# A router's expert inputs split before the norm's rsqrt is known, the rsqrt applied per token slot, and token counts in one fp32r pass

## The chip, the core and the metric

One core of one Trainium2 chip runs the whole program. A core has TensorE (PE, matmuls, with PEld for its weight loads), VectorE (DVE), ScalarE (ACT), GpSimd (POOL) and SyncE (SP, which issues most DMAs). They run side by side and wait for one another by semaphores. The metric is the device time of one execution in microseconds.

## The reference, cut to what matters

Two transformer blocks run one after the other over 256 tokens of width 1024, in float32, with two layers each. The second layer of the second block ends in a mixture of experts, and this is the part that the change touches:

```python
h = rmsnorm(x, g_ffn[l])                      # x * rsqrt(mean(x*x) + 1e-6) * g
logits = h @ w_router                         # 256 x 8
top_val, top_idx = lax.top_k(logits, 2)
top_w = jax.nn.softmax(top_val, axis=-1)
combine = sum(one_hot(top_idx, 8) * top_w)
for e in range(8):                            # width 1408
    g, u = jnp.split(h @ w_gu_e[e], 2, axis=-1)
    out += combine[:, e:e+1] * ((jax.nn.silu(g) * u) @ w_dn_e[e])
```

## The kernel before, in words

Every large product is done in three passes of TensorE's fp32r format: each operand is split into a high part (a copy rounded to fp32r, made by ScalarE) and a low part (the remainder, made by VectorE), and high x high, high x low and low x high are summed in PSUM. Weights come as pieces of up to 1 MB. SyncE loads them into a ring of six raw buffers (`RAW`), ScalarE writes the high part and VectorE the remainder (`rest`, line 1306) into a ring of three (`SPLIT`), and a raw buffer is free for the next load when the remainder is done.

There is no planner. Each engine has its program written out in order, in one function for each engine, and the order of the lines is the order of the work.

The layer's last norm is number 7 (`LAST_NORM`). Each 128 x 512 quarter of x is finished by an addition out of PSUM on VectorE (`add_to_x`, line 1452), then TensorE turns it (`turn_quarter`), ScalarE or VectorE stores the turned quarter (lines 727 and 2057), and ScalarE squares and sums it (`norm_squares`, line 739). VectorE adds the sums (`norm_sums`, lines 1351 and 1355), ScalarE takes Ln and Exp (lines 752 and 754) and VectorE refines the rsqrt (`refine_rows`, lines 1363 to 1367). TensorE multiplies the turned x, with the gain in the router's weights, by the router's weights (`router_products`); the logits are turned back (`turn_small`) and VectorE multiplies them by the rsqrt (line 2073). Comparisons of all pairs of the eight logits (lines 2079 to 2084) give the two chosen experts of each token. Three fp32 matmuls (lines 3014 to 3017), with a triangle of ones and with ones, count for each token how many earlier ones chose the same expert: this is the token's slot. VectorE then writes selection matrices (`pick`, line 2095).

All of the program's engines read the largest count and branch. With at most 128 tokens for every expert (the branch that runs here) the tokens of an expert are gathered into 128 slots by matmuls with the selection matrix (`gather_first`, line 3145, and `gather`), two experts at a time. They read x times the gain (`times_gain`, line 1961, on VectorE), times the rsqrt, split in high (`rows_high`, line 1173, ScalarE) and low (`rows_low`, line 2063, VectorE), in four chunks of 128 x 512. ScalarE and VectorE split the gathered tokens again (lines 678 and 2163). Then `few_tokens` runs for each expert: gate and up products in six blocks, ScalarE's silu of the gate (line 1230), VectorE's product with the up value (line 2175), a turn, another split, the down product, and a scatter back to x.

Where TensorE has to wait in the router, `keep_busy` (line 2368) gives it matmuls whose result nobody reads. GpSimd has nothing to do in the router; after it, it copies the turned selections and token weights of the next expert (lines 655 and 658).

Of the kernel before, what the change touches and what calls it, by code (L numbers as in the profile page):

```python
# [10 lines left out]
P = 128  # L11
S = 256
# [159 lines left out]
def program(nc, ctx, a, consts, out):  # L172
# [65 lines left out]
    stack = sb("stacked_identities", [P, H], F32R)  # L238
    most = sb("most_tokens", [1, 1], I32)
    wcur = sb("token_weights_now", [P, 2, TT])  # L240
    silu_table = sb("silu_table", [1, 1])
# [169 lines left out]
    def rs_bank(n):  # L411
        return psum[5 if n == 5 else 1 if n in LATE else 6 if n else 4][:, S:2 * S]
    rs_row = rb_rows[:, 0, :]
    q_trig = ta[:, 4608:4608 + 4 * TT * (ROPE // 2)].rearrange("p (i t d) -> p i t d", i=4, t=TT)
# [167 lines left out]
    def _(pool):  # L582
# [67 lines left out]
        pool.dma_start(gain_rows, a["g_ffn_2"][1:2, :].to_broadcast([P, D])).then_inc(small_in, 16)  # L650
        pool.wait_ge(r_most, 1)
# [19 lines left out]
    def _(act):  # L671
# [51 lines left out]
        def store_turned(i):  # L723
# [269 lines left out]
        for l in range(2):  # L993
# [173 lines left out]
            else:  # L1167
                norm_squares(LAST_NORM)
                act.wait_ge(rs_done, LAST_NORM + 1)
                def rows_high(i):  # L1170
                    t, half = ROW_CHUNKS[i]
                    act.wait_ge(xg_ready, i + 1)
                    copy(row_chunk(hn_hi, t, half), row_chunk(nat, t, half), scale=stat[:, 1, t:t + 1]).then_inc(hn_high, 1)
                for i in range(3):
                    rows_high(i)
# [5 lines left out]
                rows_high(3)  # L1181
# [38 lines left out]
                def few_tokens(it, i, last):  # L1220
# [73 lines left out]
    def _(dve):  # L1294
# [487 lines left out]
        for l in range(2):  # L1782
# [271 lines left out]
            else:  # L2054
                norm_sums()
                dve.wait_ge(h_turned, 4 * LAST_NORM + 4)
                V.tensor_copy(x_turned[:, 1, 1, :, :], last_turned_bank(1, 1)[:, :].rearrange("p (k n) -> p k n", n=P)) \
                    .then_inc(xt_out_v, 1)
                refine_rows(rs_done, whole=True)
                def rows_low(i):  # L2060
                    t, half = ROW_CHUNKS[i]
                    dve.wait_ge(hn_high, i + 1)
# [1178 lines left out]
```

## Time and profile before

| | |
|---|---|
| three runs, median (lowest to highest) | 1666.01 us (1665.6 to 1668.48) |
| the profiled execution | 1667.36 us, span 1665.5 us |
| PE busy | 1632.2 us (98%), 9480 matmuls |
| DVE busy | 1248.8 us (75%) |
| ACT busy | 982.0 us (59%) |
| POOL busy | 88.0 us (5%) |
| HBM read | 379.12 MB |

The span goes from the first to the last instruction of the profiled execution; the device time has some time around it. Busy shares are means over stages with different limits. PEclk is the TensorE clock that was granted: 1.00 is 2.4 GHz and 0.50 is 1.2 GHz. The router lies at 1229 to 1247 us, the experts at 1247 to 1660 us.

### The profile page before, as it was taken

How to read it: one execution, taken by the hardware profiler on the slowest of the kernel's cores; microseconds unless marked ns; L12 is line 12 of the kernel's file. 1: busy time of each engine (PE TensorE's matmuls, PEld its weight loads, DVE VectorE, ACT ScalarE, POOL GpSimd, SP SyncE). 2: the span in 40 equal slices, each digit the busy share in tenths (PEclk: the TensorE clock that was granted, in tenths of full speed). 3: DMA queues.
4: the chain of work that ended last, by engine and by line, in shares of the span. 5: the costliest groups of instructions: out<-in, count | busy, mean ns of one | idle time of the engine just before them, and what ended most of it. 6: DMA issues, size and time to landing. Idle time of an engine off the chain costs nothing.

```text
span 1665.5 us, 25170 instructions
## 1 busy us (share of the span) xinstructions
PE 1632.2 (98%) x9480; PEld 1368.3 (82%) x9480; DVE 1248.8 (75%) x1640; ACT 982.0 (59%) x1348; POOL 88.0 (5%) x105
## 2 busy tenths in 40 slices
PE   8999999999999999999999999999999999999998
PEld 5867888877777888899988888899988787887876
DVE  3876988877778565568676666568588988899887
ACT  4675544466754445546655445546657777677774
POOL 2150000004200000000000000000000000000000
PEclk9999999999999999999999999999999999999999
DMA  9747788845548555644365555544348999999994
GB/s 344 248 183 270 253 293 289 268 157 172 209 161 293 180 199 177 200 152 152 102 202 179 200 180 198 177 152 149 118 152 285 344 346 333 338 323 343 345 336 163
DMA packets 263287, 381.58 MB, mean 229 GB/s; under 512 B 8299, under 2 KB 197025, under 8 KB 263186
## 3 DMA queue, kind: packets, MB, share of 16 engines
q1 hardware_dynamic: 261520, 377.26, 67.9%
q0 software_dynamic: 1104, 1.76, 0.4%
q8 instruction: 67, 1.10, 0.3%
q10 hardware_dynamic: 562, 1.18, 0.2%
q14 instruction: 34, 0.28, 0.0%
HBM read 379.12 MB, written 1.05 MB: 228 GB/s over the span
## 4 chain that ended last, share of the span: by engine, by line
PE 82%; DVE 9%; ACT 4%; DMA 1%; issue 1%; POOL 1%; ACTq 0%; DVEq 0%
PE bank L2257 56%; PE bank L2305 10%; PE bank L2307 5%; DVE w_low L1306 4%; PE bank L2353 3%; ACT w_high L678 3%; DVE mod_sums L1424 1%; DMA raw<-in_w_in_dram 1%; PE bank L2851 1%; PE bank L2401 1%; PE bank L2601 1%; DVE turned L1387 1%; PE bank L2629 1%; DMA x<-in_x_dram 1%; DVE h_high_and_low L1376 0%
## 5 line engine op out<-in xcount | busy, mean ns | idle before, releaser
L1306 DVE TENSOR_TENSOR w_low<-raw,w_high 128x2048 fp32r<-128x2048 f32 (+3 forms) x314 | 687.1, 2192 | 175.8 <-ACT w_high L678 174.1
L678 ACT ACTIVATE w_high<-raw 128x2048 fp32r<-128x2048 f32 (+2 forms) x334 | 596.5, 1792 | 181.7 <-PE bank L2257 178.8
L2257 PE MATMUL bank<-w_high,h_high_and_low 128*128 128x512 f32 (+2 forms) x1536 | 484.5, 386 | 7.0 <-DVE w_low L1306 6.2
L2257 PEld LDWEIGHTS bank<-w_high,h_high_and_low 128*128 128x128 f32 x1536 | 285.4, 188 | 69.6 <-DVE w_low L1306 12.2
L2257 PE MATMUL bank<-w_low,h_high_and_low 128*128 128x512 f32 (+2 forms) x768 | 291.5, 380 | 0.0
L2305 PE MATMUL bank<-h_high_and_low,w_high 128*128 128x512 f32 x864 | 221.0, 394 | 2.9 <-DVE turned L2002 1.4
L2257 PE MATMUL bank<-w_high,act_high 128*128 128x512 f32 x544 | 213.5, 392 | 2.8 <-DVE act_low L1760 2.1
L2257 PE MATMUL bank<-w_low,act_high 128*128 128x512 f32 x544 | 211.5, 389 | 0.0
L2257 PE MATMUL bank<-w_high,act_low 128*128 128x512 f32 x544 | 211.2, 388 | 0.0
L2305 PEld LDWEIGHTS bank<-h_high_and_low,w_high 128*128 128x128 f32 x864 | 155.7, 188 | 34.0 <-issue 5.1
L2257 PEld LDWEIGHTS bank<-w_low,h_high_and_low 128*128 128x128 f32 x768 | 144.7, 188 | 24.1
L2257 PE MATMUL bank<-h_high_and_low,w_high 128*128 128x256 f32 x768 | 140.8, 285 | 0.0
L678 ACT ACTIVATE turned<-bank 128x256 f32<-128x256 f32 (+1 forms) x119 | 46.5, 396 | 149.2 <-PE bank L2307 146.7
L2307 PEld LDWEIGHTS bank<-h_high_and_low,w_low 128*128 128x128 f32 x864 | 120.3, 190 | 10.1
L2307 PE MATMUL bank<-h_high_and_low,w_low 128*128 128x256 f32 x864 | 123.3, 282 | 0.0
L2257 PEld LDWEIGHTS bank<-w_high,act_high 128*128 128x128 f32 x544 | 102.3, 188 | 24.3 <-DVE act_low L1760 2.7
L2257 PEld LDWEIGHTS bank<-h_high_and_low,w_high 128*128 128x128 f32 x768 | 119.3, 191 | 0.8 <-issue 0.8
L2257 PEld LDWEIGHTS bank<-w_high,act_low 128*128 128x128 f32 x544 | 102.1, 188 | 21.6
L2257 PEld LDWEIGHTS bank<-w_low,act_high 128*128 128x128 f32 x544 | 102.4, 188 | 18.8
L2257 PE MATMUL bank<-h_high_and_low,w_low 128*128 128x256 f32 x384 | 108.5, 283 | 0.0
L2257 PEld LDWEIGHTS bank<-h_high_and_low,w_low 128*128 128x128 f32 x384 | 73.5, 191 | 0.0
L1424 DVE SCALAR_TENSOR_TENSOR mod_sums<-raw,c_columns,mod_sums 128x512 f32<-128x512 f32 x70 | 52.5, 751 | 2.1
(350 smaller groups left out, 1772.2 us busy)
## 6 DMA issues: line engine op xcount, KB each, us to landing
raw<-in_w_gu_exp_dram SPq DMA_DIRECT2D x160, 512.0 KB, 5.6
raw<-in_w_in_dram SPq DMA_DIRECT2D x52, 1024.0 KB, 5.3
raw<-in_w_mod_dram SPq DMA_DIRECT2D x48, 1024.0 KB, 5.4
raw<-in_w_dn_exp_dram SPq DMA_DIRECT2D x40, 1024.0 KB, 6.5
raw<-in_w_mlp_in_dram SPq DMA_DIRECT2D x32, 1024.0 KB, 5.5
raw<-in_w_mlp_out_dram SPq DMA_DIRECT2D x32, 1024.0 KB, 5.0
raw<-in_w_gu_dense_dram SPq DMA_DIRECT2D x22, 1024.0 KB, 5.1
raw<-in_w_out_dram SPq DMA_DIRECT2D x16, 1024.0 KB, 5.2
```

Of the source, the lines that this page charges most:

```text
L678: return nc.scalar.activation(dst, src, ACT.Copy, scale=scale)
L1306: V.tensor_tensor(wlo[w % SPLIT][:, 0:n], raw[raw_of(w) % RAW][:, 0:n], whi[w % SPLIT][:, 0:n].bitcast(F32), ALU.subtract).then_inc(raw_us ...
L1387: V.scalar_tensor_tensor(f, turned_bank(n, k), scale(k), rs_row, ALU.mult, ALU.mult).then_inc(h_float, 1)
L1424: ins = V.scalar_tensor_tensor(acc, vk, ccol[:, k:k + 1], acc, ALU.mult, ALU.add)
L2257: ins = T.matmul(out, lhsT, rhs, start=start and i == 0, stop=stop and i == len(pairs) - 1)
L2305: T.matmul(banks[f][:, :], wh[:, columns(f, k)], h_parts[:, k, :, :], start=k == 0, stop=False, skip_group_check=True)
L2307: return T.matmul(banks[f][:, S:2 * S], wl[:, columns(f, k)], hhi[:, k, :], start=False, stop=k == KD - 1, skip_group_check=True)
L2353: return T.transpose(out, src, ident)
L2401: ins = T.matmul(mod_strips_of(l, s)[32 * g:32 * g + 32, :], ccol[:, 2 * q + k:2 * q + k + 1].to_broadcast([P, 32]), rows[:, g, :, :], sta ...
L2601: ins = T.matmul(psum[e][:, S * t:S * t + S], qT[:, m, P * t:P * t + P], kT[:, m, :], start=True, stop=True)
L2629: ins = T.matmul(psum[4][DH * e:DH * e + DH, 0:S], v, pturn[:, e, S * kt:S * kt + S], start=kt == 0, stop=kt == TT - 1, skip_group_check=True)
L2851: ins = T.matmul(bank[DH * e:DH * e + DH, P * kt:S], v, pturn[:, e, S * kt:S + P * kt], start=kt == 0, stop=kt == 1, skip_group_check=True)
```

## The change

The chunks that the gathers read are x times the gain alone. ScalarE's high copies lose their scale and are put in earlier: two of them between the third and the fourth square, two behind the norm's Exp. The low parts go from VectorE to GpSimd, as plain subtractions. In the branch for many tokens nothing else changes but where the spread rsqrt is stored.

The rsqrt is applied behind the gate and up products, per slot: ScalarE's silu takes it as its scale and VectorE's product as a column scalar (`rs_now`). The rsqrts of expert 0's slots come from two small matmuls between the halves of the first gather; those of the others from a row reduction on VectorE of the turned selection against the spread rsqrt row (`rsqrts_of`), one in expert 0 and six in expert 1; later experts copy a column (`next_rsqrts`). For that the rsqrt is spread on TensorE (`spread_rs`) in place of one keep-busy matmul, and ScalarE stores the row behind its table load.

The counts' left operands (copied once to fp32r by ScalarE) and the chosen flags are fp32r. On VectorE the store of the last turned quarter goes ahead of both norm sums, and the fourth `times_gain` goes ahead of the wait for the logits.

```diff
@@ gpsimd
+        for i, (t, half) in enumerate(ROW_CHUNKS):
+            pool.wait_ge(hn_high, i + 1)
+            nc.gpsimd.tensor_tensor(row_chunk(hn_lo, t, half), row_chunk(nat, t, half), row_chunk(hn_hi, t, half).bitcast(F32),
+                                    ALU.subtract).then_inc(hn_low, 1)
         pool.wait_ge(r_most, 1)
@@ scalar
+        def rows_high(i):
+            t, half = ROW_CHUNKS[i]
+            act.wait_ge(xg_ready, i + 1)
+            copy(row_chunk(hn_hi, t, half), row_chunk(nat, t, half)).then_inc(hn_high, 1)
...
                 if n == LAST_NORM and i == 3:
-                    for j in range(3):
-                        store_turned(j)
+                    rows_high(0)
+                    store_turned(0)
+                    store_turned(1)
+                    rows_high(1)
+                    store_turned(2)
...
+                copy(count_rows, con2[:, C_TRI:C_TRI + S])
                 norm_squares(LAST_NORM)
-                act.wait_ge(rs_done, LAST_NORM + 1)
-                for i in range(3):
-                    rows_high(i)
+                rows_high(2)
+                rows_high(3)
                 act.wait_ge(r_max, 1)
...
-                rows_high(3)
...
-                        nc.scalar.activation(sgate[:, b % 2, 0:n], psum[b % 2][:, 0:n], ACT.Silu).then_inc(f_one[3], 1)
+                        now = (i + b // 6) % 2
+                        nc.scalar.activation(sgate[:, b % 2, 0:n], psum[b % 2][:, 0:n], ACT.Silu, scale=rs_now[:, now:now + 1]) \
+                            .then_inc(f_one[3], 1)
...
                     load_silu()
+                    act.wait_ge(rs_spread, LAST_NORM + 1)
+                    copy(late_row, rs_bank(LAST_NORM)).then_inc(rs_out, 1)
@@ vector
-                norm_sums()
                 dve.wait_ge(h_turned, 4 * LAST_NORM + 4)
                 V.tensor_copy(x_turned[:, 1, 1, :, :], last_turned_bank(1, 1)[:, :].rearrange("p (k n) -> p k n", n=P)) \
                     .then_inc(xt_out_v, 1)
+                norm_sums()
                 refine_rows(rs_done, whole=True)
-                def rows_low(i):
-                    t, half = ROW_CHUNKS[i]
-                    dve.wait_ge(hn_high, i + 1)
-                    V.scalar_tensor_tensor(row_chunk(hn_lo, t, half), row_chunk(nat, t, half), stat[:, 1, t:t + 1],
-                                           row_chunk(hn_hi, t, half).bitcast(F32), ALU.mult, ALU.subtract).then_inc(hn_low, 1)
...
                 V.tensor_copy(srows[:, :], psum[6][:, 0:S]).then_inc(s_rows, 1)
+                times_gain(3)
                 dve.wait_ge(r_logit, 2)
...
-                V.tensor_scalar(chosen, chosen, 2.0, None, ALU.is_lt).then_inc(r_chosen, 1)
+                V.tensor_scalar(chosen_now, ahead_of, 2.0, None, ALU.is_lt).then_inc(r_chosen, 1)
...
-                times_gain(3)
-                rows_low(0)
...
-                        V.tensor_tensor(sprod[:, b % 2, 0:n], sgate[:, b % 2, 0:n], psum[b % 2][:, n:2 * n], ALU.mult) \
-                            .then_inc(f_two[3], 1)
+                        now = (i + b // 6) % 2
+                        V.scalar_tensor_tensor(sprod[:, b % 2, 0:n], psum[b % 2][:, n:2 * n], rs_now[:, now:now + 1],
+                                               sgate[:, b % 2, 0:n], ALU.mult, ALU.mult).then_inc(f_two[3], 1)
+                    def rsqrts_of(e, dst):
+                        step(V.tensor_tensor_reduce(slot_parts, pickT[:, e, :], late_row, 1.0, 0.0, ALU.mult, ALU.add, dst))
...
+                        if b == 3 and not end:
+                            if opening:
+                                dve.wait_ge(p_stored, 1 + 3 * i)
+                                rsqrts_of(i + 1, rs_now[:, 1 - i:2 - i])
+                                for e in range(3, NE if i else 3):
+                                    rsqrts_of(e, rs_slots[:, e:e + 1])
+                            else:
+                                next_rsqrts(it * 2 + i + 1, 1 - i)
...
-                    for j in range(1, 4):
-                        rows_low(j)
+                    dve.wait_ge(rs_out, LAST_NORM + 1)
                     for b in range(4):
+                        if b == 3:
+                            dve.wait_ge(gathered, 4)
+                            V.tensor_copy(rs_now[:, 0:1], psum[5][:, 0:1])
                         gather_low(b, b + 1, None, FIRST_BANKS[b])
@@ tensor
                 turn_small(2, psum[6]).then_inc(r_logit, 1)
-                keep_busy(6, 1, w)
+                spread_rs(LAST_NORM)
+                keep_busy(5, 1, w)
                 pe.wait_ge(r_chosen, 1)
-                tri, chosen = con2[:, C_TRI:C_TRI + P], route[:, 40:56]
-                T.matmul(psum[7][:, 0:16], tri, chosen, start=True, stop=True, skip_group_check=True)
+                before, all_rows, chosen = count_rows[:, 0:P], count_rows[:, P:2 * P], chosen_now
+                T.matmul(psum[7][:, 0:16], before, chosen, start=True, stop=True, skip_group_check=True)
...
+                        if half == 0:
+                            for t in range(TT):
+                                T.matmul(psum[5][:, 0:1], pick[:, t, 0, :].bitcast(F32), stat[:, 1, t:t + 1], start=t == 0, stop=t == 1)
```

## Rows read from the trace of the kernel before

**Rows 1.** Windows: busy us (count) of PE, PEld, DVE, ACT, POOL, PEclk, DMA share, GB/s

```profile
1240.00:1245.00 5.00, 5.00 (x21) 4.57 (x22) 4.00 (x11) 2.29 (x4) 0.00 (x0) 0.51 0.00 0
...
1300.00:1350.00 50.00, 49.62 (x249) 41.58 (x248) 46.05 (x39) 36.21 (x36) 2.38 (x2) 1.00 1.02 343
```

**Rows 2.** Waits at 1262 to 1650 us: us in total, times, longest us

```profile
PE bank L2257 <- DVE w_low L1306: 5.2, 11, 0.7
```

**Rows 3.** Chain of waits through the router: start us, us, what

```profile
1240.78 1.91 PE bank L2368 x4
```

**Rows 4.** Timeline of VectorE in the router: start us, us, what

```profile
1229.88 2.28 DVE L1306 TENSOR_TENSOR w_low<-raw,w_high 128x2048 fp32r<-128x2048 f32 x1
...
1232.09 0.68 DVE L1961 TENSOR_TENSOR natural<-x,probs_turned 128x512 f32<-128x512 f32 x1
1232.91 0.69 DVE L1452 TENSOR_TENSOR x<-x,bank 128x512 f32<-128x512 f32 x1
...
1234.89 0.69 DVE L2057 COPY turned<-bank 128x512 f32<-128x512 f32 x1 [0.15 <-DVE statistics L1355]
...
1236.08 0.16 DVE L1367 TENSOR_TENSOR statistics<-statistics 128x2 f32<-128x2 f32 x1
...
1237.40 0.17 DVE L2073 TENSOR_TENSOR probs<-bank,statistics 128x16 f32<-128x16 f32 x1 [0.70 <-PE bank L2804]
...
1239.11 0.17 DVE L2084 TENSOR_SCALAR probs<-probs 128x16 f32<-128x16 f32 x1
```

**Rows 5.** Timeline of ScalarE in the router

```profile
1230.06 0.64 ACT L739 ACTIVATE probs<-x 128x512 f32<-128x512 f32 x1 [0.16 <-DVE x L1452]
...
1234.58 0.48 ACT L752 ACTIVATE statistics<-statistics 128x1 f32<-128x1 f32 x2
1235.09 0.20 ACT L754 ACTIVATE statistics<-statistics 128x2 f32<-128x2 f32 x1
```

**Rows 6.** Timeline of TensorE's matmuls from the counts on

```profile
1239.34 0.61 PE L3014 MATMUL bank<-probs,constants 128*128 128x16 f32 x2
...
1240.21 0.57 PE L3017 MATMUL bank<-probs,ones 128*128 128x8 f32 x2
...
1242.49 1.91 PE L3145 MATMUL bank<-picks,h_rows_high 128*128 128x256 f32 x8
1244.19 1.42 PE L3145 MATMUL bank<-picks,h_rows_low 128*128 128x256 f32 x8
1245.45 1.12 PE L3145 MATMUL bank<-picks,h_rows_high 128*128 128x256 f32 x8
1246.40 1.12 PE L3145 MATMUL bank<-picks,h_rows_low 128*128 128x256 f32 x8
```

**Rows 7.** Windows of half a microsecond where the granted clock changes

```profile
1238.00:1238.50 0.50, 0.50 (x3) 0.40 (x2) 0.43 (x3) 0.22 (x1) 0.00 (x0) 0.54 0.00 0
...
1244.50:1245.00 0.50, 0.50 (x5) 0.50 (x5) 0.00 (x0) 0.00 (x0) 0.00 (x0) 0.64 0.00 0
```

**Rows 8.** Timelines of VectorE and GpSimd where they run side by side

```profile
97.82 1.83 DVE L1641 TENSOR_TENSOR natural<-turned 128x256 f32<-128x256 f32 x2
97.94 1.43 POOL L642 TENSOR_TENSOR dilated_bias<-dilated_bias,constants 128x512 f32<-128x512 f32 x1
...
107.27 0.41 DVE L1658 CUSTOM_DVE_ANT_0 probs<-bank,dilated_bias 128x256 f32<-128x256 f32 x1
107.30 1.27 POOL L642 TENSOR_TENSOR turned<-turned,constants 128x512 f32<-128x512 f32 x1
...
412.69 1.34 POOL L642 TENSOR_TENSOR dilated_bias<-dilated_bias,constants 128x512 f32<-128x512 f32 x1
412.93 1.13 DVE L1632 TENSOR_SCALAR statistics<-statistics 128x16 f32<-128x16 f32 x1
```

**Rows 9.** Groups by line and form, whole span: count, busy us, mean ns, idle before

```profile
L2175 DVE TENSOR_TENSOR natural<-natural,bank 128x256 f32<-128x256 f32 x40 | 16.6, 414 | 3.1 <-ACT natural L1230 3.1
...
L1387 DVE SCALAR_TENSOR_TENSOR turned<-bank,mod_columns,reciprocal_sums_spread 128x256 f32<-128x256 f32 x32 | 14.7, 478 | 2.7 <-ACT reciprocal_sums_spread L678 2.6
```

More of the change, by code:

```diff
@@ L238, in program @@
     stack = sb("stacked_identities", [P, H], F32R)
+    count_rows, chosen_now = pick_now[:, 0, :], pick_now[:, 1, 0:TT * NE]
     most = sb("most_tokens", [1, 1], I32)
     wcur = sb("token_weights_now", [P, 2, TT])
+    rs_now = sb("slot_rsqrts_now", [P, 2])
+    rs_slots = sb("slot_rsqrts", [P, NE])
     silu_table = sb("silu_table", [1, 1])
@@ L2069, in _ @@
                 V.tensor_copy(srows[:, :], psum[6][:, 0:S]).then_inc(s_rows, 1)
+                times_gain(3)
                 dve.wait_ge(r_logit, 2)
-                lg, ex, chosen, slot = (route[:, c:c + 16] for c in (0, 16, 40, 200))
+                lg, ex, ahead_of, slot = (route[:, c:c + 16] for c in (0, 16, 40, 200))
+                chosen = chosen_now.bitcast(F32)
                 mx, total = route[:, 32:34], route[:, 34:36]
@@ L2082, in _ @@
                 step(V.tensor_tensor(big, big, same, ALU.add))
-                step(V.tensor_reduce(by_tile(chosen), big, AX.X, ALU.add))
-                V.tensor_scalar(chosen, chosen, 2.0, None, ALU.is_lt).then_inc(r_chosen, 1)
+                step(V.tensor_reduce(by_tile(ahead_of), big, AX.X, ALU.add))
+                V.tensor_scalar(chosen_now, ahead_of, 2.0, None, ALU.is_lt).then_inc(r_chosen, 1)
                 step(V.tensor_reduce(mx, by_tile(lg), AX.X, ALU.max))
                 V.tensor_scalar(mx, mx, -1.0, None, ALU.mult).then_inc(r_max, 1)
-                times_gain(3)
-                rows_low(0)
                 dve.wait_ge(r_chosen, 1)
@@ L2174, in product_slots, with next_rsqrts @@
                         dve.wait_ge(f_one[3], at(b + 1, 6))
-                        V.tensor_tensor(sprod[:, b % 2, 0:n], sgate[:, b % 2, 0:n], psum[b % 2][:, n:2 * n], ALU.mult) \
-                            .then_inc(f_two[3], 1)
+                        now = (i + b // 6) % 2
[3 more added lines that the diff above has]
+                        step(V.tensor_tensor_reduce(slot_parts, pickT[:, e, :], late_row, 1.0, 0.0, ALU.mult, ALU.add, dst))
+                    def next_rsqrts(e, now):
+                        all_of = rs_slots[:, e:e + 1] if isinstance(e, int) else rs_slots[:, bass.ds(e, 1)]
+                        V.tensor_tensor(rs_now[:, now:now + 1], all_of, ones[:, 0:1], ALU.mult)
                     def low_slots(b):
@@ L3010, in _ @@
                 turn_small(2, psum[6]).then_inc(r_logit, 1)
-                keep_busy(6, 1, w)
+                spread_rs(LAST_NORM)
+                keep_busy(5, 1, w)
                 pe.wait_ge(r_chosen, 1)
-                tri, chosen = con2[:, C_TRI:C_TRI + P], route[:, 40:56]
-                T.matmul(psum[7][:, 0:16], tri, chosen, start=True, stop=True, skip_group_check=True)
-                T.matmul(psum[7][:, 8:24].rearrange("p (i e) -> p i e", e=NE), ones[:, :],
+                before, all_rows, chosen = count_rows[:, 0:P], count_rows[:, P:2 * P], chosen_now
+                T.matmul(psum[7][:, 0:16], before, chosen, start=True, stop=True, skip_group_check=True)
+                T.matmul(psum[7][:, 8:24].rearrange("p (i e) -> p i e", e=NE), all_rows,
                          chosen[:, 0:8].unsqueeze(1).to_broadcast([P, 2, NE]), start=False, stop=True, skip_group_check=True)
-                T.matmul(psum[7][:, 16:24], ones[:, :], chosen[:, 8:16], start=False, stop=True, skip_group_check=True) \
+                T.matmul(psum[7][:, 16:24], all_rows, chosen[:, 8:16], start=False, stop=True, skip_group_check=True) \
                     .then_inc(r_place, 1)
@@ L3177, in _ @@
                 with pe.Else():
-                    spread_rs(LAST_NORM)
+                    pe.wait_ge(rs_out, LAST_NORM + 1)
                     pe.wait_ge(r_comb, 1)
```

7 lines of the change are left out of this document (2 added, 5 removed).

## The prediction

> **What bounds the kernel now.** Start with the windows by stage [rows 1]. In an expert stretch TensorE is busy 49.62 of 50 us and the DMA share is 1.02: both are full, and the waits of that stage [rows 2] show TensorE standing 5.2 us in 388 for a weight remainder. So what comes after the router is a train at fixed pace, and it starts when the router lets it. Between 1240 and 1245 us the DMA moves nothing: all six raw buffers are full, and the first comes free only behind the gathers. Therefore each microsecond by which the gathers end earlier or later should come out at the end, one for one. Then read the chain of waits through the router [rows 3] and the timelines of VectorE, ScalarE and TensorE there [rows 4 to 6]. The chain: last quarter of x (VectorE, 1232.91), turned on TensorE, squares and rsqrt, logits normed (1237.40), chosen experts (1239.11 + 0.17 = 1239.28), three count matmuls, four keep-busy matmuls (1240.78 + 1.91 = 1242.69), 32 gather matmuls, first expert product at 1247.5. Last, the granted clock [rows 7]: it is at its lower level (1.2 GHz) from 1238.0 to about 1244.7, after TensorE had stood still for VectorE. Eight gather matmuls cost 1.70 us at that level (1242.49 to 1244.19) and 0.95 at the higher (1245.45 to 1246.40) [rows 6].
>
> **1. The count matmuls.** Three fp32 matmuls start 0.43 us apart ((1240.21 - 1239.34) / 2), and from the chosen experts to the end of the third pass 1.5 us [rows 3, 6]. In one pass the nearest one-pass matmul takes 0.21 at this clock, and it has 256 columns instead of 16; so the three take between 0.3 (half of that each) and 0.65 with the fill. I take 0.5: **-0.95 us** on the path (ends -0.65 and -1.1). The profile counts two records to one fp32 matmul [rows 6]. The Trainium skill, FP8 and Floating Point Precision, TensorE Precision Notes, counts four passes; by the two records the three would come down to half, -0.65, by the four passes to a quarter, -1.0. No run here shows the count of passes itself.
>
> **2. The copy ahead of the sums.** VectorE's copy of the last turned quarter (0.69) stood at 1234.89 in the shadow of ScalarE's Ln and Exp (1234.58 to 1235.29) [rows 4, 5]. Now it stands ahead of both norm sums, and ScalarE's Ln waits for the first of them. Copy from about 1234.4 (a turn of 0.7 behind the last quarter of x at 1233.60) to 1235.1, sum 0.16, Ln at 1235.3, 0.7 later than before; the rsqrt is refined some 0.55 later. It costs **+0.5 us**; zero if TensorE turned earlier, which nothing here does.
>
> **3. The four low parts on GpSimd.** VectorE loses four multiply-subtracts. One stood between the chosen experts and the counts, but TensorE's chain ended beside it, and the three others lay under the gathers. Their removal by itself gives nothing. GpSimd gets four subtractions of 128x512 with two SBUF operands; the same form takes 1.27 us at 107.30 [rows 8]. What matters is what they do to VectorE. At 97.82 two VectorE operations with two SBUF operands, of a size that takes 0.41 at line 2175 [rows 9], take 1.83: the second waits until GpSimd's ends (97.94 + 1.43 = 99.37) and then ends 0.28 behind it. At 412.93 a 128x16 tensor-scalar takes 1.13 and ends 0.03 us after GpSimd's at 412.69 (+ 1.34). An operation with a PSUM operand at 107.27 takes its 0.41 beside GpSimd's at 107.30 [rows 8]. So VectorE's SBUF-only operations stand until GpSimd's is over, and those that read PSUM don't. At 98.2 GpSimd, which waited, came ahead of VectorE's next operation; I take that order. By it:
> - First subtraction: ready at about 1231.7 (the high copy now follows the third square, 1230.06 + 0.9, plus 0.6). VectorE's weight remainder ends at 1232.16 [rows 4]. GpSimd takes 1232.1 to 1233.35, and the gain product of 1232.09 starts then, 1.26 late. The addition behind it (1232.91 before) ends at 1234.6: last quarter of x **+1.0**.
> - Second: ready at 1234.65, behind the gain product of the third chunk, so 1235.25 to 1236.5. The copy (PSUM, 1235.4 to 1236.1) goes on, the norm sum stands until 1236.5. Ln at 1236.7, Exp over at 1237.4, refined at 1238.2 against 1236.24: **+1.95** with the 0.5 of part 2 and the 1.0 inside it.
> - Third: ready at 1238.1, takes 1238.2 to 1239.45. The fourth gain product is now ahead of the normed logits and waits: 1239.45 to 1240.1. Logits normed at 1240.05 against 1237.40: **+2.65**.
> - Fourth: ready 0.7 after that gain product, 1240.8, in the middle of the 1.88 us of small comparisons (1237.40 to 1239.28 before), all SBUF: it adds 1.25. Chosen at 1243.2: **+3.9**.
>
> The rule weighed here is the Trainium skill's, SBUF — State Buffer, section SBUF: two separate sides: the read and write pair that VectorE and GpSimd share is locked for a whole instruction, whoever starts first. It names no winner at a hand-over. The trace agrees with the lock (1.83 for two of 0.41) and gives the winner once. Were VectorE to win each hand-over, the chosen experts would come about 0.6 earlier, and the sum below would be +3.4.
>
> **4. From the chosen experts to the gathers.** +3.9 - 0.95 = **+2.95**; the four keep-busy matmuls behind the counts stay and cover the token picks as before. One of six keep-busy matmuls before the counts gives way to two small transposes of the rsqrts, equal within 0.1, in front of a wait that is longer now.
>
> **5. The gathers.** Two new fp32 matmuls (the rsqrts of expert 0's slots) stand in the middle: 2 x 0.43 at the lower clock, about half at the higher: 0.43 to 0.86. The 32 gather matmuls took 4.8 us, half of them at each level. TensorE idles more ahead of them now, an estimated 1.3 us right before the counts among it (the keep-busy matmuls end at 1241.8), so the lower level may last longer: all of it at 1.2 GHz is 4 x 1.70 = 6.8, all at 2.4 GHz 4 x 0.95 = 3.8. I take 4.8 + 0.55: **+0.55** (ends -0.6 and +2.9).
>
> **6. In the experts.** VectorE's product now has a column scalar: 0.478 against 0.414 us for 128x256 [rows 9], so 0.06 x 6 an expert, one 128x1 operation an expert (0.16), and once seven row reductions of some 0.5 (0.41 for 128x256 with two operands, and an accumulator's read, estimated at 0.1): 3 us of them in expert 1. VectorE has 4 us idle in 50 [rows 1] and prepares weights up to two pieces ahead of TensorE, so most is covered; uncovered it would be up to 2 us. ScalarE's scaled silu: 36.2 of 50 busy, covered. Value **+0.5**, bounds 0 and +2. The new copies on ScalarE (token-count constants before the squares, the rsqrt row behind the table load) lie where it waits.
>
> **Sum.** +2.95 + 0.55 + 0.5 = +4.0 us. The profiled execution took 1667.36 us (span 1665.5 and 1.86 around it): it would be 1671.4. It was 1.35 above the median of 1666.01, so the forecast for the median is **1670.0**; with the bounds of parts 1, 5 and 6 and the hand-over, 1667.6 to 1674.2.
>
> **Rivals.**
> - *GpSimd doesn't hold VectorE back here* (it is done before anyone needs the pair, or the small operations pass). For it: GpSimd's own subtractions are short, and the chain reads PSUM in part; against: 1.83 and 1.13 [rows 8]. Then parts 1, 2, 5 and 6 remain: -0.95 + 0.5 + 0.55 + 0.2 = +0.3: 1666.3.
> - *Faster: the clock holds.* If the one-pass counts and the earlier logits keep TensorE at 2.4 GHz, the keep-busy four cost 0.9 instead of 1.9 and the gathers 3.8 + 0.43 instead of 4.8; with the counts and without any hold that is -0.95 - 1.0 - 0.6 = -2.5, with the copy's order costing nothing -3 to -3.6: 1662.5. It decides if TensorE's idle between the turned quarters and the logits gets shorter than it was; against it, parts 2 and 3 lengthen that idle.
> - *Slower still: VectorE in the experts.* The reductions and the dearer products eat the 4 us of slack, and each remainder comes late to a TensorE that has none: 2 + 8 x 0.35 on top of +4: 1674.5. For it: DMA and TensorE are both full. Against: TensorE waits only 5.2 us in the stage.
>
> **How the numbers follow.** Forecast 0.60, no hold 0.20, clock holds 0.12, experts 0.08. A run of this kernel tells 0.2%, 3.3 us, from no change. The forecast's own range crosses that line: of its 0.60 I give 0.42 to slower and 0.18 to the same; of no hold 0.16 to the same, 0.02 to each side; the clock's 0.12 gives 0.10 faster and 0.02 same; experts all slower. Faster 0.12, same 0.36, slower 0.52. The range from 1664.5 to 1674 leaves out most of the clock's case and the far end of the experts'.
>
> **What would show it.** GpSimd's four subtractions between 1231 and 1243 us, with VectorE operations of over 1.2 us ending beside each of them: a gain product twice, a norm sum, a comparison. Logits normed later, the last count within 0.6 of the chosen experts, the first expert product at about 1251. If those VectorE operations keep their old durations, part 3 is wrong, and the time stays within a microsecond of before. If the first expert product is late and the end is not, the train after the router is not at fixed pace. A lower clock that ends before the gathers, or none, would speak for the second rival.

## The result, and the profile after

| | before | after |
|---|---|---|
| median (lowest to highest, runs) | 1666.77 us (1665.6 to 1668.48, 6) | 1674.84 us (1673.07 to 1678.56, 6) |
| the profiled execution, its span | 1667.36, 1665.5 us | 1673.40, 1671.6 us |
| last quarter of x, start | 1232.91 | 1233.67 |
| chosen experts, start | 1239.11 | 1243.22 |
| first expert product, start in the timeline | 1247.36 | 1251.60 |

The ratio is 1.0048, 95% interval 1.0034 to 1.0062: slower by 8.07 us, where 1670.0 was forecast with a range up to 1674.0. Of the 6.1 us that the profiled span is longer by, the router makes 4.24 (1251.60 - 1247.36); the other 1.9 are lost behind it.

VectorE in the router of the changed kernel, as in [rows 4]: start, duration, line, tile.

```profile
1229.77 2.28 DVE L1320 TENSOR_TENSOR w_low<-raw,w_high 128x2048 fp32r<-128x2048 f32 x1
...
1231.97 1.77 DVE L1975 TENSOR_TENSOR natural<-x,probs_turned 128x512 f32<-128x512 f32 x1
1233.67 0.67 DVE L1466 TENSOR_TENSOR x<-x,bank 128x512 f32<-128x512 f32 x1
...
1235.77 0.34 DVE L1365 TENSOR_SCALAR statistics<-statistics 128x2 f32<-128x2 f32 x1
...
1237.60 1.25 DVE L1381 TENSOR_TENSOR statistics<-statistics 128x2 f32<-128x2 f32 x1
...
1240.42 0.17 DVE L2084 TENSOR_TENSOR probs<-bank,statistics 128x16 f32<-128x16 f32 x1 [0.51 <-PE bank L2829]
...
1240.84 1.37 DVE L2091 TENSOR_TENSOR probs<-probs 128x128 f32<-128x128 f32 x1
...
1243.22 0.17 DVE L2095 TENSOR_SCALAR picks_turned_now<-probs 128x16 fp32r<-128x16 f32 x1
```

GpSimd in the same stretch, all that it does there:

```profile
1231.60 1.60 POOL L657 TENSOR_TENSOR h_rows_low<-natural,h_rows_high 128x512 fp32r<-128x512 f32 x1 [41.19 <-ACT h_rows_high L686]
1234.50 1.59 POOL L657 TENSOR_TENSOR h_rows_low<-natural,h_rows_high 128x512 fp32r<-128x512 f32 x1 [1.30 <-ACT h_rows_high L686]
1237.57 1.26 POOL L657 TENSOR_TENSOR h_rows_low<-natural,h_rows_high 128x512 fp32r<-128x512 f32 x1 [1.49 <-ACT h_rows_high L686]
1240.65 1.42 POOL L657 TENSOR_TENSOR h_rows_low<-natural,h_rows_high 128x512 fp32r<-128x512 f32 x1 [1.81 <-ACT h_rows_high L686]
```

Read the two side by side, and call it a hold where an operation of VectorE's lasts until one of GpSimd's is over. A gain product that took 0.68 takes 1.77, the last step of the rsqrt takes 1.25 instead of 0.16, a comparison 1.37 instead of 0.28. The rsqrt's step ends 0.02 behind the end of a GpSimd subtraction (1237.57 + 1.26 = 1238.83), the comparison 0.14 (1242.07 and 1242.21), and the gain product 0.54 behind it (1233.20 and 1233.74), which is about its own length. The norm sum at 1235.77 is held for 0.18 only: it ends at 1236.11, 0.02 behind GpSimd's second subtraction (1234.50 + 1.59 = 1236.09). The subtraction at 1231.60 shows 1.60 instead of 1.26: GpSimd waited in its turn, until about the end of VectorE's weight remainder (1229.77 + 2.28 = 1232.05), and then came ahead of the gain product.

TensorE from the logits' turn on, as in [rows 6], and the windows that answer to [rows 1, 7] (PE, PEld, DVE, ACT, POOL, granted clock, DMA share, GB/s):

```profile
1239.36 1.02 PE L2829 MATMUL bank<-constants,small_logits 128*128 128x8 f32 x4 [2.60 <-DVE small_logits L2078]
...
1243.45 0.38 PE L3040 MATMUL bank<-picks_turned_now 128*128 128x16 f32 x1 [0.41 <-DVE picks_turned_now L2095]
...
1243.90 0.35 PE L3043 MATMUL bank<-picks_turned_now 128*128 128x8 f32 x1
...
1245.96 1.91 PE L3171 MATMUL bank<-picks,h_rows_high 128*128 128x256 f32 x8
...
1251.60 0.39 PE L2282 MATMUL bank<-w_high,h_high_and_low 128*128 128x512 f32 x1
```

```profile
1239.00:1249.00 10.00, 9.23 (x33) 7.79 (x34) 5.05 (x17) 3.11 (x7) 1.42 (x1) 0.50 0.00 1
...
1300.00:1350.00 50.00, 48.01 (x234) 39.45 (x233) 45.57 (x48) 33.92 (x33) 2.38 (x2) 1.00 1.00 330
```

TensorE stood 2.60 us for the logits, then its granted clock is at 1.2 GHz for ten microseconds, where it was 6.8 before. The counts start 0.22 apart instead of 0.43. In the expert stretch 1.6 us of TensorE are gone (48.01 against 49.62). Waits of TensorE at 1262 to 1650 us (us, times, longest), answering to [rows 2], and the chain of waits at that place:

```profile
PE bank L2282 <- DVE w_low L1320: 5.4, 11, 0.7
...
PE bank L2282 <- DVE act_low L2195: 1.6, 1, 1.6
```

```profile
1334.16 2.29 DVE w_low L1320
1336.45 0.34 DVE small_logits L2188
...
1338.23 0.42 DVE small_logits L2188
...
1339.16 2.29 DVE w_low L1320
1341.46 0.34 DVE act_low L2195
```

The six row reductions of expert 1 (line 2188) stand in one row between two weight remainders. TensorE then waits 1.6 us, once, for the remainder of the activations (`act_low`) behind them; the kernel before has no such wait.

### The profile page after: what moved, and what is told of

Same layout as the page of the kernel before. It is cut to its first block, busy times and chain, and to the rows that moved or that the text cites. A ratio compares the mean times of both kernels' runs of the same rounds, so it can differ in the third digit from the quotient of the medians.

```text
span 1671.6 us, 25202 instructions
## 1 busy us (share of the span) xinstructions
PE 1634.3 (98%) x9482; PEld 1369.2 (82%) x9482; DVE 1255.2 (75%) x1656; ACT 986.6 (59%) x1350; POOL 93.9 (6%) x109
## 4 chain that ended last, share of the span: by engine, by line
PE 82%; DVE 10%; ACT 4%; issue 1%; DMA 1%; POOL 1%; ACTq 0%; SPq 0%; DVEq 0%
PE bank L2282 55%; PE bank L2330 10%; PE bank L2332 5%; DVE w_low L1320 5%; PE bank L2378 3%; ACT w_high L686 3%; DVE mod_sums L1438 1%; PE bank L2876 1%; PE bank L2426 1%; DMA raw<-in_w_in_dram 1%; PE bank L2626 1%; PE bank L2654 1%; DMA x<-in_x_dram 1%; DVE turned L1401 1%; DVE h_high_and_low L1390 0%
```

## The experiments

Each time is a median minus the median of the kernel before that ran beside it. The two starts, of the operation that gives the chosen experts and of the first expert product, are from the timeline of the one profiled run, so they hold what the clock did in that run too.

| kernel | us above before (runs) | ratio, 95% | chosen start | first product |
|---|---|---|---|---|
| after | +8.07 (6) | 1.0034 to 1.0062 | 1243.22 | 1251.60 |
| after, again | +7.17 (5) | 1.0038 to 1.0066 | 1242.45 | 1250.35 |
| low parts on VectorE (e1) | +2.04 (11) | 1.0003 to 1.0021 | 1239.43 | 1246.63 |
| low parts late on GpSimd (e2) | +6.92 (5) | 1.0032 to 1.0059 | 1239.30 | 1250.90 |
| reductions spread (e3) | +4.70 (7) | 1.0017 to 1.0039 | 1242.91 | 1249.40 |
| more keep-busy (e4) | +4.63 (7) | 1.0018 to 1.0041 | 1242.58 | 1249.06 |
| spread and keep-busy (e10) | +3.73 (8) | 1.0013 to 1.0034 | 1242.63 | 1249.12 |
| the same, low parts on VectorE (e6) | +0.77 (11) | 0.9998 to 1.0016 | 1239.37 | 1246.27 |
| the same, sums ahead of the copy (e5) | +0.51 (11) | 0.9996 to 1.0014 | 1239.07 | 1245.96 |
| before, one-pass counts, keep-busy (e8) | -0.80 (11) | 0.9993 to 1.0011 | 1238.78 | 1245.60 |
| before, keep-busy (e9) | -1.30 (12) | 0.9987 to 1.0007 | 1238.68 | 1245.52 |
| before, counts, keep-busy, order (e11) | -1.10 (11) | 0.9987 to 1.0005 | 1238.85 | 1245.41 |
| one operand on GpSimd (e7) | +2.76 (8) | 1.0003 to 1.0026 | 1241.06 | 1247.81 |

**Where the low parts are made.** First they went back to VectorE, behind the picks, with the rest of the change kept.

```diff
@@ gpsimd: the four subtractions removed
@@ vector, branch for few tokens
+                    for j, (t, half) in enumerate(ROW_CHUNKS):
+                        dve.wait_ge(hn_high, j + 1)
+                        V.tensor_tensor(row_chunk(hn_lo, t, half), row_chunk(nat, t, half), ...
```

> The changed kernel with the four low parts back on VectorE, as plain subtractions behind the token picks; GpSimd does nothing in the router. Everything else of the change stays. If GpSimd's subtractions hold VectorE back: the second gain product (1.77 us in the changed kernel), the last step of the rsqrt (1.25) and the equal-comparison (1.37) fall to 0.68, 0.16 and 0.29; the experts are chosen at about 1239.9 us instead of 1243.4, the first expert product starts at about 1248.2 instead of 1251.6, and the time falls by 3 to 4 us against the changed kernel, to some 2 us above the kernel before. Rival, the new order does it (the copy ahead of the sums, the fourth gain product ahead of the logits): the chosen experts come within 1 us of 1243.4 and the time stays within 1 us of the changed kernel.

The gain product took 0.69 and the rsqrt's step 0.16 again, and 6 of the 8.07 us were gone, more than the 3 to 4 expected. The lower clock was shorter in this profile too, 3.4 us from 1238.0 on instead of ten, so the 6 us are not the hold alone. Nor does this say yet that it is a hold by GpSimd and not its place in the order; so the subtractions stayed on GpSimd and were put behind the chosen experts, where VectorE's path is nearly over.

```diff
@@ gpsimd
+        pool.wait_ge(r_chosen, 1)
         for i, (t, half) in enumerate(ROW_CHUNKS):
             pool.wait_ge(hn_high, i + 1)
```

> The changed kernel with GpSimd's four subtractions held until the experts are chosen; the same work on the same engine, 1.3 us each, later. If the hold is what costs: the chain to the chosen experts is as in the run without GpSimd (1239.9 us), and the operations that stretch are now the token picks behind it, by one or two times 1.3 us; the first expert product at 1249 to 1250.5. Rival, GpSimd is merely slow with the low parts and the gathers wait for them: the gathers' low matmuls wait for GpSimd, the picks keep their 0.87 us for four, and the time is above that of the changed kernel.

The chosen experts were as early as in e1, yet the first product came at 1250.90, 0.4 later than the theory had it. GpSimd, VectorE and TensorE in that kernel:

```profile
1239.56 4.95 POOL L658 TENSOR_TENSOR h_rows_low<-natural,h_rows_high 128x512 fp32r<-128x512 f32 x4 [49.43 <-DVE picks_turned_now L2096]
```

```profile
1239.58 1.28 DVE L2098 TENSOR_SCALAR probs<-probs 128x2 f32<-128x2 f32 x1
...
1241.03 3.76 DVE L2105 TENSOR_SCALAR picks<-constants,probs 128x128 fp32r<-128x128 f32 x4
```

```profile
1244.85 2.07 PE L3172 MATMUL bank<-picks,h_rows_high 128*128 128x256 f32 x8 [2.61 <-DVE picks L2105]
```

The four picks took 3.76 us instead of 0.87. The first subtraction held the small step at 1239.58 (1.28 instead of 0.17), the other three held one pick each (1.12, 1.30 and 1.30 us), and the fourth pick, behind the last of them, took 0.27: VectorE and GpSimd took turns, one instruction each. TensorE waited 2.61 us for picks, not for low parts, which was the rival. So the hold goes where GpSimd goes. Against e1 the gathers start 2.97 us later (1244.85 and 1241.88); the other 1.30 of the 4.27 in the first product is the gathers themselves, which lay at 1.2 GHz to 1248.7 here.

**Which operations GpSimd holds.** The four instructions stay in their place, but each is a plain product by 1.0 with one operand; the subtraction of the rounded part is left out.

```diff
-            nc.gpsimd.tensor_tensor(row_chunk(hn_lo, t, half), row_chunk(nat, t, half), row_chunk(hn_hi, t, half).bitcast(F32),
-                                    ALU.subtract).then_inc(hn_low, 1)
+            nc.gpsimd.tensor_scalar(row_chunk(hn_lo, t, half), row_chunk(nat, t, half), 1.0, None, ALU.mult).then_inc(hn_low, 1)
```

> The changed kernel, but GpSimd writes, in the same four places, a plain copy of the row chunk (times 1.0, one operand from SBUF) instead of the chunk minus its rounded part: the low part's subtraction is left out, the low parts hold the whole chunk. The question is what of GpSimd's instruction holds VectorE: its running at all, or its two operands. Theory (the second operand: VectorE's two-operand operations and GpSimd's two-operand ones want the same read pair): the gain product of 1231.97 takes 0.68 to 0.75 instead of 1.77, the rsqrt's last step 0.16 to 0.3 instead of 1.25, the comparison 0.3 to 0.4 instead of 1.37; chosen experts at about 1239.9 to 1240.6 instead of 1243.39. Rival (any GpSimd instruction between SBUF places locks the pair for its whole length): durations of 1.2 to 1.8 us stay and the chosen experts come at 1242.5 to 1244. A third case: only some are held, by who reads two operands and who one; then the two-operand gain product and comparison show it against the one-operand operations beside them. Time 1669 to 1671.5 by the theory, 1673 to 1677 by the rival.

VectorE beside the four, and the first of them:

```profile
1231.91 1.10 DVE L1974 TENSOR_TENSOR natural<-x,probs_turned 128x512 f32<-128x512 f32 x1
...
1235.03 0.55 DVE L1364 TENSOR_SCALAR statistics<-statistics 128x2 f32<-128x2 f32 x1
...
1237.07 0.60 DVE L1380 TENSOR_TENSOR statistics<-statistics 128x2 f32<-128x2 f32 x1
...
1238.04 0.68 DVE L1974 TENSOR_TENSOR natural<-x,probs_turned 128x512 f32<-128x512 f32 x1
...
1239.80 0.58 DVE L2091 TENSOR_TENSOR probs<-probs,constants 128x128 f32<-128x128 f32 x1
```

```profile
1231.54 1.80 POOL L657 TENSOR_SCALAR h_rows_low<-natural 128x512 fp32r<-128x512 f32 x1 [41.21 <-ACT h_rows_high L685]
```

The time is the theory's; the durations and the chosen experts (1241.06) lie between the two cases. A gain product, the rsqrt's step and a comparison are still held, by 0.42, 0.44 and 0.29 us instead of 1.09, 1.09 and 1.08, and these three no longer end with GpSimd's instruction: the gain product is over at 1233.01, GpSimd's at 1233.34. The norm sum (0.55 instead of 0.16) does end with the second one. And the gain product at 1238.04 takes its plain 0.68 while GpSimd's third instruction runs (1237.04 to 1238.53). So the larger part of the hold goes with GpSimd's second operand. The form of its instruction changed with the operand, and no run separates the two; what the remaining 0.3 to 0.4 us are stays open too.

**The burst in expert 1.**

```diff
+                        if opening and i and b != 3:
+                            if b == 1:
+                                dve.wait_ge(p_stored, 4)
+                            e = {1: 3, 2: 4, 4: 5, 5: 6, 6: 7}[b]
+                            rsqrts_of(e, rs_slots[:, e:e + 1])
...
-                                for e in range(3, NE if i else 3):
-                                    rsqrts_of(e, rs_slots[:, e:e + 1])
```

> The changed kernel with the six row reductions of expert 1 spread over its six blocks, one each. If the burst of six (1336.4 to 1338.7 us in the chain) is what the first pair of experts lost (105.2 us for a pair where the kernel before has 103.2): the pair falls back to about 103.4 and the time by 1.5 to 2 us. Rival, the dearer product and silu in every block cost it: the pair stays at 105 and the time within 0.5 us.

Half came back. Measured in the chain of waits from one piece of weights in expert 0 to the same piece two experts on, first the changed kernel, then this one, then the kernel before:

```profile
1292.86 1.61 ACT w_high L686 x2
...
1399.00 0.72 ACT w_high L686
```

```profile
1290.66 1.61 ACT w_high L686 x2
...
1395.73 0.72 ACT w_high L686
```

```profile
1288.62 1.61 ACT w_high L678 x2
...
1392.74 0.72 ACT w_high L678
```

That is 106.14, 105.07 and 104.12 us: the reductions cost about 2.0 in one row and 1.0 one in each block. They take 2.8 us in all (1336.37 to 1339.13), so VectorE's idle time covers under a third of them in the row and over half when they are spread. The other profiles point the same way. From the first product to the end of the span it is 420.0 to 420.6 us in the six with the row, 418.0 to 419.4 in the four with the reductions spread, and 416.9 to 418.4 in the four without any. The median fell by more (3.4 us), and with it the mean clock of the runs rose from between 0.993 and 0.997 to between 0.996 and 0.999. The profiled run, the quickest of the seven, was at 1.2 GHz for 3.4 us and its first product came 2.2 us earlier, though nothing ahead of the experts was changed. So the clock differed between the runs; that this comes from the spreading is not shown.

**The clock.** Keep-busy matmuls in the idle times ahead of the counts, nothing else (and 9 instead of 5 ahead of the wait for the chosen experts).

```diff
                 router_products(0, 0)
+                keep_busy(3, 7, w)
                 turn_quarter(LAST_NORM, 3)
...
-                keep_busy(1, 1, w)
+                keep_busy(11, 1, w)
                 turn_small(2, psum[6]).then_inc(r_logit, 1)
```

> The changed kernel with keep-busy matmuls in the stretches in which TensorE stands: 3 ahead of the turn of the last quarter of x, 11 instead of 1 ahead of the logits' turn, 9 instead of 5 ahead of the counts. If the idle stretches bring the clock down: it stays at 2.4 GHz to the gathers, these take about 4 us instead of 5.6, the profile's span falls by 2 us and the runs draw together (mean granted clock 0.998 in each instead of 0.993 to 0.997), the median by 3 us. Rival, the clock falls all the same: then the extra matmuls at 1.2 GHz delay the counts by 1 to 2 us and the time rises by as much.

The window that was at 1.2 GHz throughout:

```profile
1239.00:1249.00 10.00, 8.79 (x58) 7.54 (x59) 6.11 (x19) 4.17 (x9) 1.28 (x1) 1.00 0.00 0
```

The first product came 2.54 us earlier than in the changed kernel and the chosen experts 0.64; the holds stayed. The median is 3.4 below it, which is more than the two profiles differ by (1.9). So the kernel was run once more.

> The changed kernel itself, on another occasion, for one question: do its some 3 us above the kernel with more keep-busy matmuls (1674.84 against 1671.60) come from a longer low stretch of TensorE's granted clock that this kernel has wherever it runs? Theory (yes): median 1673.0 to 1676.5, mean granted clock of its runs 0.993 to 0.997, and in the profile again 8 to 11 us at 1.2 GHz between 1238 and 1250. Rival (it came from where its first runs were made): median 1670.8 to 1672.8, mean clock 0.997 to 0.999, low stretch of 3 to 7 us.

The median is as the theory had it (1673.53, clocks 0.993 to 0.998), the profile is not: its run was the quickest of five, 1672.45, and its lower clock lies elsewhere and lasts some 3.4 us (window, PE busy, granted clock, DMA share, GB/s):

```profile
1244.00:1245.00 1.00, 0.61 (x3) 0.70 0.00 0
1245.00:1246.00 1.00, 1.00 (x6) 0.50 0.00 0
1246.00:1247.00 1.00, 1.00 (x6) 0.50 0.00 0
1247.00:1248.00 1.00, 1.00 (x8) 0.60 0.00 0
```

So the stretch is not the same in two runs of one kernel. The kernel's eleven runs order by their mean clock: 1672.45 at 0.998, 1673.4 at 0.996, 1678.21 and 1678.56 at 0.993; where in the other nine the lower clock lay, no trace shows. With the clock held, eight runs of e10 lie within 1.2 us, six of the changed kernel over 5.5. Holding it in the profile is no promise for every run: e8, e9 and e11, with no lower clock between 1234 and 1252 in theirs, have one or two runs each at 0.995 and 1670.7 to 1671.3 us.

**The hold alone.** With the reductions spread and the clock held, two kernels differ in where the low parts are made (and in the number of the keep-busy matmuls that hold the clock).

```diff
@@ e10: the changed kernel with e3's and e4's edits
@@ e6: the same with e1's edit, keep-busy matmuls set to 6, 7 and 5
```

> The changed kernel with the reductions spread and the keep-busy matmuls of the fourth run: of the three costs only GpSimd's hold on VectorE is left (and the copy's order). Experts chosen at 1242.7 us, first expert product at 1249, span 1667, time 1669. Against the run with the low parts on VectorE, of the same call, the hold alone is then 3.2 to 3.6 us. If the hold costs only through the clock, which is held here, the two runs lie within 1 us.

> The changed kernel with the low parts on VectorE, the reductions spread over expert 1's blocks and keep-busy matmuls set for this timing (6 ahead of the logits' turn, 7 ahead of the counts, 5 behind them): the clock should hold at 2.4 GHz. Only the order of the copy and the other parts of the change are left. Experts chosen at 1239.6 us, first expert product at about 1245.4, 418 us from there to the end as in the kernel before: a span of 1663.5 and a time of about 1665.5, 1 to 2 us below the kernel before. If the rest of the change costs something that hasn't been named, the time stays above the kernel before.

1670.34 against 1667.38 on one chip, with no run of one within 2.5 us of the other: the hold costs **2.96 us**, a little under the 3.2 to 3.6 expected, and the first product moved by 2.85. It is a net price, since in e6 VectorE makes the low parts itself, behind the picks. e6 is level with before, not below it as expected.

**What is left of the change without the hold.** e5 puts the norm sums back ahead of the copy in e6 (and 3, 2, 8, 5 keep-busy matmuls); e8 is the kernel before with the one-pass counts and keep-busy matmuls 3, 2, 9, 5.

```diff
@@ e5
+                norm_sums()
                 dve.wait_ge(h_turned, 4 * LAST_NORM + 4)
...
-                norm_sums()
@@ e8, on the kernel before
+    count_rows, chosen_now = pick_now[:, 0, :], pick_now[:, 1, 0:TT * NE]
...
-                T.matmul(psum[7][:, 0:16], tri, chosen, ...
+                T.matmul(psum[7][:, 0:16], before, chosen, ...
```

> As the run with the copy ahead, but with both norm sums ahead of the copy again, as in the kernel before (3 keep-busy matmuls ahead of the last router products, 2 ahead of the logits' turn, 8 ahead of the counts). The refined rsqrt and the chosen experts 0.5 us earlier than in that run, 1239.1 us; span and time 0.5 us lower. If the copy's order is covered, both runs agree within 0.2 us in the time of the chosen experts.

> The kernel before with only the fp32r counts taken from the change, and more keep-busy matmuls (3 ahead of the last router products, 2 ahead of the logits' turn, 9 ahead of the counts, 5 behind them). The clock holds at 2.4 GHz through the router; the counts' passes lie 0.11 us apart instead of 0.43; the first expert product at about 1244.8 us instead of 1247.4; time 2 to 3 us below the kernel before, 0.5 below or beside the mended change. If the deferred rsqrt has a gain of its own, the mended change is ahead by more than 1 us.

The copy's order is worth 0.3 in the first product and nothing that the median can tell. e8, which has none of the deferred rsqrt, is 1.3 below e5, 0.4 of it in the first product: splitting early brought no net gain, and the price of the dearer products and the spread reductions is of that size. Both missed their expected gain over before.

Then the last parts of e8: fp32 counts with the keep-busy matmuls (e9), and e8 with two VectorE jobs moved out of the place behind the chosen experts and 3 instead of 5 keep-busy matmuls behind the counts (e11).

```diff
@@ e11, on e8
                 V.tensor_copy(srows[:, :], psum[6][:, 0:S]).then_inc(s_rows, 1)
+                times_gain(3)
...
-                times_gain(3)
-                rows_low(0)
...
-                    for j in range(1, 4):
+                    for j in range(4):
                         rows_low(j)
```

> The kernel before with fp32 counts as they were, and only the keep-busy matmuls set as in the run before it that had both (3 ahead of the second half's products, 2, 9 before the counts, 5 behind). It takes the counts' dtype out of that kernel. Theory: TensorE's granted clock stays at 2.4 GHz through the router, the three counts start 0.22 apart instead of 0.11, and their end, some 0.35 later, is still hidden, since VectorE is busy until about 1240.5 with the fourth gain product and the first low part: first expert product at 1245.6 to 1246.0, time within 0.5 us of that kernel's 1665.81, so one pass is worth nothing where the clock holds. Rival: the counts are on the path, first product 0.3 to 0.5 later, time 1666.1 to 1666.6, level with before.

> The kernel before with counts in one pass, keep-busy matmuls 3, 2, 9 and 3, and two VectorE jobs taken out of the place between the chosen experts and the counts' reading: the fourth gain product goes ahead of the logits (VectorE stands 0.70 us there), the first low part behind the token picks. Theory (the path then runs chosen, counts, slots, picks, gathers without a wait for VectorE's own work): chosen at 1238.9 to 1239.1, slots at 1239.6 to 1239.8 instead of 1240.47, gathers from 1240.3 to 1240.6 instead of 1241.71, first product 1244.6 to 1245.1 instead of 1245.83 in the same kernel with the old order, time 1664.5 to 1665.3, which is 1.3 to 2.1 below before. Rival (the low parts, now 0.7 later, gate the second eight gathers, and what the counts gain is lost there): first product 1245.3 to 1245.9, time 1665.3 to 1666.2.

e9 is as its theory said to within 0.1 us (first product 1245.52 with fp32 counts, 1245.60 with one pass): where the clock holds and VectorE is busy, one pass is worth nothing here. In e11 the rival came true. VectorE (token count, first low parts) and TensorE (gathers) there:

```profile
1239.68 0.15 DVE L2093 TENSOR_REDUCE most_tokens<-bank 1x1 int32<-1x8 f32 x1 [0.38 <-PE bank L3020]
...
1240.97 2.74 DVE L2065 SCALAR_TENSOR_TENSOR h_rows_low<-natural,statistics,h_rows_high 128x512 fp32r<-128x512 f32 x4 [0.16 <-issue]
```

```profile
1240.99 1.18 PE L3148 MATMUL bank<-picks,h_rows_high 128*128 128x256 f32 x8 [0.63 <-DVE picks L2097]
1242.44 1.22 PE L3148 MATMUL bank<-picks,h_rows_low 128*128 128x256 f32 x8 [0.26 <-DVE h_rows_low L2065]
```

The gathers began 0.72 earlier than in e8 (1241.71), the low parts held the second eight back, and the first product kept 0.19 of it. e8, e9 and e11 are about a microsecond below before and no interval leaves 1.0 out: no version here is shown to beat it.

## Why the prediction was right in kind and wrong in size

Direction and mechanism came as put. The train behind the router is at fixed pace: from the first product to the first of the two marks under the burst it is 41.26 us in all three kernels. And GpSimd's subtractions hold VectorE on the way to it. By its steps:

- **Part 1**, -0.95: measured -0.64. From the start of the first count to the end of the third it is 0.80 (1243.45 to 1244.25) against 1.44 [rows 6]. Three counts 0.22 apart at 1.2 GHz are half of 0.43, as the profile's two records to one fp32 matmul have it. The Trainium skill (FP8 and Floating Point Precision, TensorE Precision Notes) counts four passes. The time does not come down to a quarter; whether the passes are four inside is not shown, since each of these matmuls of 16 columns has its 128 x 128 weight load beside it (0.3 us each).
- **Part 2**, +0.5: 0.3 by e5 and e6.
- **Part 3**, four holds, +3.9 at the chosen experts: +4.11 (1243.22 - 1239.11), 3.26 of it by the holds (e10 against e6). The last quarter of x came +0.76 instead of +1.0. The second hold cost the norm sum only 0.18, since GpSimd was done at 1236.09 and not at 1236.5 as put. So Exp was over at 1236.97 instead of the 1237.4 put, the third subtraction started at 1237.57, and its hold fell on the rsqrt's last step and not on the fourth gain product. The logits came +3.02 instead of +2.65. GpSimd won each hand-over, as taken. The Trainium skill (SBUF — State Buffer, SBUF: two separate sides) has the pair locked for the whole instruction. The rows of the changed kernel and of e2 agree for two operands. For one operand of GpSimd's they do not: e7's held operations were over before it in three places of four, and a gain product ran beside it at its plain 0.68.
- **Parts 4 and 5**, +3.5 up to the first product: +4.24. The counts lack 0.3, the holds are 0.2 dearer, and the gathers took 5.64 instead of 4.87 (+0.77 where +0.55 was put). TensorE stood 0.41 us right before the counts, not the estimated 1.3: the keep-busy matmuls came later and at the lower clock. Its long wait, 2.60, was the one for the logits.
- **Part 6**, +0.5: about +1.9. Of 2.0 between the two pieces above, 1.1 went with the spreading. The argument that VectorE's 4 us of idle time in 50 would cover most of 3 us of reductions was wrong for a row of six, which stands in front of one piece and made one wait of 1.6 us.
- **The step to the median** was the largest miss: the profiled run was taken as 1.35 us above the median, and this was carried over. The changed kernel's profiled run is 1.44 below its median. That is 2.8 us. 0.76 of it is no matter of the change: with three more runs the median of the kernel before rose from 1666.01 to 1666.77. 0.59 is the profiled run of before above its own median of six. The other 1.44 goes with the clock: three of the changed kernel's six runs have a lower mean clock (0.993 to 0.995) than the profiled one (0.996), and with the clock held in the router (e4) the median came down by 3.4.

These three close the account: forecast 1670.0, +0.74 router, +1.4 experts, +2.8 median, 1674.9 against 1674.84. The step that failed is then the last one of the sum, from one profiled run to the median (2.8 of the 4.8 us), and behind it the term of the lower clock: part 5 gave it +0.55 with an end of +2.9 and left its spread over runs out, where holding the clock (e4) was worth 3.4 in the median. Part 6, the reductions put as mostly covered, comes next.

In medians, each above its own before: e8 -0.80; deferred rsqrt with spread reductions and the copy's order +1.57 (e6); the hold +2.96 (e10); reductions in a row +0.90 (e4); lower clock +3.44 (after). Each term is a difference to the row in front of it, so they add up to +8.07 by themselves; that is no check of any of them. The first three ran on one chip and e4 on another, so the last two terms are the least sure. The kernel before may pay the clock too: e9's first product is 1.84 earlier than before's, its median 1.30 lower, which its interval does not tell from nothing.

Of the rivals, "no hold" and "clock holds" are out (1.77, 1.25, 1.37; 0.50 in the window). "VectorE in the experts" was right for the burst and not for every product: 0.48 against 0.41 us, and the later pairs of experts are longer by 0.1 to 0.2 us only. Its price, 1674.5, lies 0.3 from the measured time by luck: it has 4.8 us lost in the experts, where 1.9 were. In the second rival -3 to -3.6 doesn't follow from its terms, whose -2.5 already has nothing for the copy's order.

## What to carry to other kernels

Work moved to an idle engine can be paid on another: GpSimd's two-operand subtractions were paid on VectorE, up to about one subtraction's length for an operation that met one. Look where each instruction will lie, and count it as a wait on the critical engine. Work spread over idle shares must be laid beside the pieces that it delays, one by one. And a forecast for a median needs the spread of the runs, above all where a granted clock changes in the stretch in question.

## What the runs showed that was not expected

- Four subtractions of GpSimd's alternate strictly with four operations of VectorE's (a 128x2 step and three picks), 1.2 us a turn (4.95 us for the four in e2).
- In eleven of the fourteen profiles (all but before, e2 and the first one of after) the first gather starts 1.31 or 1.32 us behind the start of the token count's reduction (1240.30 and 1241.61 in e9, 1239.68 and 1240.99 in e11): it is the same with fp32 and with one-pass counts. The last pick ends 0.17 or 0.18 before that start each time; in e2, where the picks come long behind the count, the gathers follow the last pick by 0.06. That the branch on the count is what they wait for in the eleven would fit, and is not shown.
- The lower clock of the changed kernel begins before 1239 in one profile and behind 1244 in another, though TensorE's wait for the logits is 2.60 us in both; between its quickest and slowest runs lie 6.1 us (1672.45 and 1678.56).
